# Prompt attention: the scores of the causal branches stay in PSUM, and the copy of their unmasked part is left out

**Trace summary.** One profiled execution on the slowest core, in us unless ns is written; L12 is line 12 of the kernel. 1 busy time (PEld: TensorE's weight loads), 2 busy tenths in 40 slices (PEclk: granted clock), 3 DMA queues, 4 the chain that ended last, 5 costly groups with the idle time before them and its releaser, 6 DMA issues.

```text
span 1853.8 us, 29151 instructions
## 1 busy us (share of the span) xinstructions
PE 1756.3 (95%) x12051; PEld 1596.6 (86%) x12051; DVE 806.4 (43%) x1467; ACT 633.0 (34%) x1095; POOL 107.6 (6%) x137
## 2 busy tenths in 40 slices
PE   3999998999999998999799999999979899999998
PEld 2888887999999998998677687787749899999998
DVE  2777788234323345344578811111135533323332
ACT  1666665222133312224245531222121433112220
POOL 0000000000000000000500031122000000000000
PEclk9999998999999999999669965555569999999999
DMA  9233230454353542332220073455213123322331
GB/s 308 92 120 153 110 118 24 144 161 151 115 176 126 174 136 79 116 110 87 79 65 1 1 196 117 124 158 158 65 46 91 57 87 92 104 68 82 88 110 64
DMA packets 183230, 201.78 MB, mean 109 GB/s; under 512 B 9750, under 2 KB 166909, under 8 KB 180413
## 3 DMA queue, kind: packets, MB, share of 16 engines
q1 hardware_dynamic: 167109, 111.10, 20.1%
q0 software_dynamic: 11680, 89.10, 14.1%
q10 hardware_dynamic: 4352, 0.34, 0.2%
HBM read 195.29 MB, written 31.40 MB: 122 GB/s over the span
## 4 chain that ended last, share of the span: by engine, by line
PE 85%; DMA 5%; DVE 5%; ACT 2%; SPq 1%; issue 1%; POOL 0%; ACTq 0%; DVEq 0%; POOLq 0%; PEldq 0%
PE PS L771 18%; PE PS L773 17%; PE PS L772 17%; PE PS L1107 7%; PE PS L732 3%; PE PS L734 3%; PE PS L733 3%; PE PS L718 3%; PE PS L1035 2%; PE PS L1003 2%; PE PS L1081 2%; PE PS L1017 1%; DMA BIG<-in_cache_slc_kv,IXS 1%; DMA BIG<-in_cache_dil_kv 1%; PE PS L1065 1%
## 5 line engine op out<-in xcount | busy, mean ns | idle before, releaser
L771 PE MATMUL PS<-HNH,WHI 128*128 128x272 f32 x1408 | 408.6, 290 | 7.3 <-DVE HNL L1553 6.3
L772 PE MATMUL PS<-HNL,WHI 128*128 128x272 f32 x1408 | 406.6, 289 | 0.0
L773 PE MATMUL PS<-HNH,WLO 128*128 128x272 f32 x1408 | 406.0, 288 | 0.0
L1185 ACT ACTIVATE WHI<-WR 128x1024 fp32r<-128x1024 f32 (+3 forms) x144 | 164.6, 1152 | 326.7 <-DMA WR<-in_ffn_in 129.0
L771 PEld LDWEIGHTS PS<-HNH,WHI 128*128 128x128 f32 x1408 | 266.8, 189 | 9.9 <-issue 7.2
L773 PEld LDWEIGHTS PS<-HNH,WLO 128*128 128x128 f32 x1408 | 267.4, 190 | 0.0
L772 PEld LDWEIGHTS PS<-HNL,WHI 128*128 128x128 f32 x1408 | 267.3, 190 | 0.0
L1481 DVE TENSOR_TENSOR WLO<-WR,WHI 128x1024 fp32r<-128x1024 f32 (+3 forms) x144 | 192.4, 1343 | 162.8 <-ACT WHI L1185 161.9
L1489 DVE TENSOR_TENSOR PT<-PS,PT 64x512 fp32r<-64x512 f32 x256 | 176.3, 689 | 60.0 <-ACT PT L1192 57.2
L771 PE MATMUL PS<-HIDH,WHI 128*128 128x272 f32 x704 | 202.4, 287 | 0.0
L773 PE MATMUL PS<-HIDH,WLO 128*128 128x272 f32 x704 | 202.4, 287 | 0.0
(11 more groups left out here) (309 smaller groups left out, 2661.7 us busy)
## 6 DMA issues: line engine op xcount, KB each, us to landing
WR<-in_ffn_in SPq DMA_DIRECT2D x88, 512.0 KB, 3.7
WR<-in_ffn_out SPq DMA_DIRECT2D x32, 704.0 KB, 4.6
out_dil_s<-in_cache_dil_kv POOLq DMA_DIRECT2D x8, 2044.0 KB, 9.3
WR<-in_w_in SPq DMA_DIRECT2D x14, 648.0 KB, 5.6
BIG<-in_cache_dil_kv SPq DMA_DIRECT2D x8, 512.0 KB, 6.3
WR<-in_cache_dil_kv SPq DMA_DIRECT2D x8, 512.0 KB, 6.0
WR<-in_w_out SPq DMA_DIRECT2D x8, 512.0 KB, 3.9
out_dil_s<-in_cache_dil_kv POOLq DMA_DIRECT2D x8, 508.0 KB, 5.4
```

The lines of the kernel that those rows point to most:

```text
L771: pe.matmul(out, a[0], b[0], start=first, stop=False)
L772: pe.matmul(out, a[0], b[1], start=False, stop=False)
L773: return pe.matmul(out, a[1], b[0], start=False, stop=last)
L1185: act.activation(WHI[:, sl, 0:n], RAW[:, sl, 0:n], ACT.Copy).then_inc(w_hi, 1)
```

**Starting point.**

| what | value |
|---|---|
| three timed runs | 1867.40, 1872.62, 1876.16 us (median 1872.62) |
| the profiled execution | 1855.64 us, span 1853.8 us |
| mean granted TensorE clock over the span | 0.896 |
| busy over the span | PE 1756.3 us (95%), PEld 1596.6 us (86%), DVE 806.4 us (43%), ACT 633.0 us (34%) |
| the stage that the change touches | 921.4 us (first L1775 and L1003) to 1073.3 us (last L1856) |

**Task.**

```python
def masked_softmax(s, mask, axes):
    s = jnp.where(mask, s, -jnp.inf)
    m = jnp.max(s, axis=axes, keepdims=True)
    e = jnp.exp(s - m)
    den = jnp.sum(e, axis=axes, keepdims=True)
    p = e / jnp.where(den > 0, den, 1.0)
...
    # nsa(): per head, with gates g0, g1, g2
    return gates[..., 0:1] * o_cmp + gates[..., 1:2] * o_slc + gates[..., 2:3] * o_win
...
    # dilated_group(): a query attends to itself and to distances d, 2d, ..., w behind it
    s = jnp.einsum('bqhd,bqkhd->bhqk', qb, kg).astype(jnp.float32) * SCALE
    p, lse = masked_softmax(s, valid[None, None], (-1,))
```

**Change tried.** In the sparse units the scores no longer go to SBUF ahead of the exponential. The mask of the diagonal tile is added in place in PSUM, the maxima are taken from PSUM (two reductions, one for each branch, since the two lie in different banks), the exponential reads PSUM and writes `SB`. The plain copy is gone. In exchange a bank that held a branch of a sparse unit may only be written again when the exponentials of that whole unit are done, so `scores` waits for `pa["exp"]` instead of `pa["sev"]` there. The dilated units are as before.

```diff
+        unit_of = [u for u, U in enumerate(units) for _ in U["br"]]
...
                     if B >= 3:
-                        pe.wait_ge(pa["sev"], B - 2)
+                        before = unit_of[B - 3]
+                        if units[before]["nsa"]:
+                            pe.wait_ge(pa["exp"], before + 1)
+                        else:
+                            pe.wait_ge(pa["sev"], B - 2)
...
-                    last = act.activation(SB[:, u % 3, x, 0:n], SB[:, u % 3, x, 0:n], ACT.Exp,
+                    src = PS[:, (U["s0"] + x) % 3, 0:n] if U["nsa"] else SB[:, u % 3, x, 0:n]
+                    last = act.activation(SB[:, u % 3, x, 0:n], src, ACT.Exp,
...
-                    if n:
+                    if n and not U["nsa"]:
                         src, dst = PS[:, B % 3, 0:n * P], s[:, 0:n * P]
-                        if b["off"] is None:
-                            V.tensor_copy(dst, src)
-                        else:
...
-                    V.tensor_tensor(s[:, n * P:(n + 1) * P], PS[:, B % 3, n * P:(n + 1) * P], const(b["diag"]),
+                    own = PS[:, B % 3, n * P:(n + 1) * P]
+                    V.tensor_tensor(own if U["nsa"] else s[:, n * P:(n + 1) * P], own, const(b["diag"]),
                                     ALU.add).then_inc(pa["sev"], 1)
...
                 if U["nsa"]:
-                    link(V.tensor_reduce(MX[:, u % 3, 0:2], SB[:, u % 3, 0:2, 0:(i + 1) * P], AX.X, ALU.max))
+                    for x in range(2):
+                        ins = V.tensor_reduce(MX[:, u % 3, x:x + 1], PS[:, (U["s0"] + x) % 3, 0:(i + 1) * P], AX.X, ALU.max)
+                    link(ins)
```

More of the change, by code:

```diff
@@ L1802, in lift @@
                     s = SB[:, u % 3, x, :]
-                    if n:
+                    if n and not U["nsa"]:
                         src, dst = PS[:, B % 3, 0:n * P], s[:, 0:n * P]
-                        if b["off"] is None:
-                            V.tensor_copy(dst, src)
-                        else:
-                            m = const(b["off"]).unsqueeze(1).to_broadcast([P, n, P])
-                            V.tensor_tensor(dst.rearrange("p (j c) -> p j c", c=P),
-                                            src.rearrange("p (j c) -> p j c", c=P), m, ALU.add)
-                    V.tensor_tensor(s[:, n * P:(n + 1) * P], PS[:, B % 3, n * P:(n + 1) * P], const(b["diag"]),
+                        m = const(b["off"]).unsqueeze(1).to_broadcast([P, n, P])
+                        V.tensor_tensor(dst.rearrange("p (j c) -> p j c", c=P),
+                                        src.rearrange("p (j c) -> p j c", c=P), m, ALU.add)
+                    own = PS[:, B % 3, n * P:(n + 1) * P]
+                    V.tensor_tensor(own if U["nsa"] else s[:, n * P:(n + 1) * P], own, const(b["diag"]),
                                     ALU.add).then_inc(pa["sev"], 1)
```

**Forecast.** The stage was taken as bound by TensorE's work in fixed order, so its waits count: 1.2 + 1.7 + 1.05 + 0.4 + 1.6 + 0.5 + 0.4 = 6.9 us on 1872.62 gives 1879.5 us, range 1873 to 1888.

**After the run.** About level: a run takes 0.39% more time than it did.

Before: 1872.87 us (median of 12 runs, 1867.40 to 1879.19). After: 1880.05 us (12 runs, 1873.25 to 1885.31). The ratio is **1.0039, 95% interval 1.0022 to 1.0056**: 4 to 10 us slower. Repeated runs can see the difference, though it is about the 0.5% that the prediction took as the least that can be told. The forecast was 1879.5 us.

A forecast was written before the change was run, and what follows sets the result against it.

The forecast's parts named there:

- Mechanism: Scores' second branch waits for the previous unit's exponentials, delaying TensorE's later work; VectorE's saved 15.2 us of copies is mostly hidden.
- Tile 1, 4 x 0.43 = 1.7: Four rounds of tile 1: the second branch of the scores starts 0.43 us late in each, 1.7 us.
- Tile 2, 1.05: Rounds of tile 2: three waits of 0.21 us and one of 0.42 at the dilated unit's scores, 1.05 us.
- Tile 3, 0.4: Tile 3: sparse rounds unchanged, only the round with the dilated unit's scores waits, 0.41 us.
- Tile 0 and the first of tile 1, 6 x 0.2 = 1.2: Four rounds of tile 0 and the first two of tile 1, at half clock: 0.2 us each, 1.2 us.
- The start, 1.6: Stage start: unit 1's second branch waits for unit 0's exponentials, so TensorE's first transpose comes 1.6 us later.
- Boundary 2 to 3, 0.4: Boundary to tile 3: 0.4 us lost, taken between 0 and 0.8, since the copies saved there are longer.
- Boundary 1 to 2, 0.5: Boundary to tile 2: second branch 0.79 us late, a copy of 0.42 gone, 0.13 added: 0.5 us lost.
- VectorE in PSUM, taken at the floor: Additions written into PSUM cost the same 0.28 us as into SBUF; the ceiling is half as much again.
- VectorE's busy time, near 112 us: Sign that the forecast is right: VectorE's busy time in the stage falls from 124.0 to near 112 us.
- Rival 2, the clock: New pauses lower TensorE's clock, adding 4 to 8 us, about 1886 us; chance 0.13, with 0.01 for near 80 us.

The follow-up runs named there:

- experiment 1: Kernel before with only the new waits of scores for the unit's exponentials, copies, reductions and exponentials still through SBUF: 1882.29 us, ratio to before 1.0038.
- experiment 2: Kernel before with the 36 plain copies left out and nothing in their place, so stale numbers are read: 1871.37 us, ratio to before 0.9994.
- experiment 3: Kernel after, but each branch's bank is released by its own exponential, not by the whole unit's: 1873.84 us, ratio to before 0.9997.
- experiment 5: Kernel after with its release per unit, but tile 0's sparse units go through SBUF as before: 1876.44 us, ratio to before 1.0012.
- experiment 8: Kernel after, unchanged, run again for a second profile: 1883.16 us, one execution.
- experiment 4: Kernel after with a release per branch, and tile 0's sparse units through SBUF with the old release: 1873.10 us, ratio to before 0.9997.
- experiment 6: Kernel after with one more wait: the first branch of scores also waits for all exponentials of the unit before; 1897.2 us, ratio to before 1.0131.

**Why the prediction was right.**

- **Mechanism: right.** The second branch of `scores` waits for the unit's exponentials, everything of TensorE stands behind it, and VectorE's relief buys nothing. Experiments 1 to 3 show it from three sides: the wait alone gives 1.0038, the relief alone 0.9994, PSUM operands with an earlier release 0.9997. That the forecast came within 0.6 us of the measured median is partly luck, since the interval is 3 us wide to either side. The stage itself grew by 7.9 us against a sum of 6.9: nearly every term was a little low.
- **Tile 1, 4 x 0.43 = 1.7:** 1.87 measured, 0.47 a round. The semaphore's 0.05 was right, and so was the 0.11 for starting again; whether that is the weight load, as the sum has it, is not shown. Two parts erred against each other. The branch was due earlier than halfway: the sum put it at 967.62, and the trace has it at 967.55, 0.07 earlier (as much in the other tiles: 1001.91 and 1043.00 against 1001.97 and 1043.07). The exponentials from PSUM were better than taken: they end 0.85 us after the scores start and not 0.92, 0.07 and not 0.04. Together 0.43 + 0.07 - 0.03 = 0.47.
- **Tile 2, 1.05:** 1.20, from 0.24 and 0.46 a round against 0.21 and 0.42. **Tile 3, 0.4:** 0.51, the dilated unit's round 0.45 and the sparse rounds 0.02 each, so "unchanged" held within what the sum allows.
- **Tile 0 and the first of tile 1, 6 x 0.2 = 1.2:** 1.13 + 0.33 = 1.46. At the clock of 0.50 a round costs 0.28, since the restart is slower there too: the second matmul of a run starts 0.37 behind the first (935.27 to 935.64), and those of a longer run are 0.21 apart, so 0.16.
- **The start, 1.6:** 1.79 (926.97 - 921.40 = 5.57 before, 929.42 - 922.06 = 7.36 after). The predicted chain is there link by link: the exponentials of unit 0 end at 925.20, the scores start at 925.26, VectorE reduces at 926.42, and the transpose follows.

```profile
925.00 0.20 ACT L1350 ACTIVATION_READ_ACCUMULATOR BIG<-PS,SM 128x1 f32 x1
...
925.26 1.22 PE L1009 MATMUL PS<-QTR 64*128 64x128 f32 x4 [1.53 <-issue]
...
926.42 0.49 DVE L1822 TENSOR_REDUCE SM<-PS 128x1 f32<-128x128 f32 x2
...
929.42 0.69 PE L1023 MATMUL PS<-CO,BIG 128*128 128x128 f32 x2 [0.62 <-DVE BIG L1850]
```

  The trace calls the 1.53 "issue", but experiments 1 and 5 show what it is: with the wait it comes, and with tile 0 as before it is gone.
- **Boundary 2 to 3, 0.4:** 0.40 at the same clock (experiments 5 and 8). **Boundary 1 to 2, 0.5: not measured, and in keeping with an estimate.** Both profiles of before had the dip of the earlier trace rows there (15.82), after had none (15.12) or a longer one (18.40), so no pair of these two at the same clock exists. A dip as long as that of before cost after 18.86 - 17.50 = 1.36 us at the other boundary; without it before would have taken some 14.5 here, and the loss would be near 0.7. That is an estimate from these figures. The part that the copies give back is measured: 0.34 us (experiment 2), against the 0.42 of the sum. The stall on VectorE's chain did shrink, as the sum assumed.
- **VectorE in PSUM, taken at the floor: near it.** The addition into PSUM took 298 ns (48 of them) against 284 into SBUF (24), the reduction of 512 columns 686 against 676 from SBUF. The exponential of 512 took 684 from PSUM and 707 from SBUF, and its read of the sum 205 against 187. The gain of a unit is thus a few hundredths of a microsecond, 0.06 in the rounds of tile 1 above. From the groups by form, after:

```profile
L1816 DVE TENSOR_TENSOR PS<-PS,CO 128x128 f32<-128x128 f32 x48 | 13.9, 298 | 23.7 <-PE PS L1009 23.4
...
L1350 ACT ACTIVATION_READ_ACCUMULATOR BIG<-PS,SM 128x1 f32 x48 | 9.8, 205 | 0.0
...
L1350 ACT ACTIVATE BIG<-PS,SM 128x512 f32<-128x512 f32 x12 | 8.1, 684 | 0.0
L1822 DVE TENSOR_REDUCE SM<-PS 128x1 f32<-128x512 f32 x12 | 7.7, 686 | 0.2
...
L1816 DVE TENSOR_TENSOR BIG<-PS,CO 128x128 f32<-128x128 f32 x24 | 6.8, 284 | 2.2 <-PE PS L1009 1.9
...
L1350 ACT ACTIVATION_READ_ACCUMULATOR BIG<-BIG,SM 128x1 f32 x24 | 4.5, 187 | 0.0
```

- **VectorE's busy time, near 112 us:** 114.8. The copies gave back less than the 15.2 us of their own row: leaving them out takes 11.2 us off VectorE's busy time (experiment 2, 113.1 us from 918.83 to 1075.28, against 124.3 before), and most of the gap is an overlap of records: a copy's ends 967.82 + 0.29 - 968.02 = 0.09 us behind the start of the addition that follows it, 3.2 us for 36. The reductions added 21.3 - 19.7 = 1.6 us and the additions into PSUM 48 x 0.014 = 0.7; none of it is on the path of the rounds.
- **Rival 2, the clock:** dips of the kind that it describes happen, but in before as well as after, and in experiments 2 to 4, where no round waits for its scores. The pauses of 0.2 us in the rounds leave the clock at 1.00 (after, 986 to 1024, and experiment 5, 1022 to 1078). Whether the late or long dips of after are more frequent than those of before, two profiles of each don't settle; the measured ratio leaves at most 1.0056 - 1.0037 = 0.2%, some 3.6 us, beyond the sum. The mean clock over the span, which is there for every timed run, has a median of 0.892 in the twelve of after, and 0.893 in the wait alone against 0.891 in the 34 of before that ran with it, so a lasting drop is not in sight. Experiments 1 to 4 all had a dip at the boundary 2 to 3, and neither profile of before had one; what brings it there is not shown.

**What to carry to other kernels.**

Taking work off an engine with 82% busy time in a stage is worth nothing if another engine's fixed order sets the pace; what counts is what the edit does to that engine's waits. When an operand stays in PSUM instead of being copied out, its bank is held until its last reader, so compare the end of that reader with the start of the matmul that wants the bank, round by round: here, in tile 1, the reader ended 0.31 us behind that start, with 0.05 more for the semaphore and 0.11 for the restart, and 13 rounds of the stage lost 0.24 to 0.48 us each. If the reader handles several banks, let it free each one on its own; that alone took the loss in the rounds back here, from 1.0039 to 0.9997, though not the 1.4 us at the start.

**What the runs showed of the hardware.**

- The rise from 1.2 to 2.4 GHz in tile 1 came at different places. The first round of tile 1 begins (at its first `tevac` copy) 0.2 us behind the rise in the first profile of before (963.44 and 963.2), and nearly at it in its second and in the first of after (965.4 and 967.3); but the rise came 1.5 us behind that point in the second profile of after (968.6), 5.5 in the wait alone (975.2) and 6.1 with the copies left out (966.9), though the latter's rounds of tile 0 are those of before. A later rise stretches what falls under it: the first round of tile 1 took 5.45 us in experiments 1 and 2 and 3.23 before. TensorE had no idle time ahead of the rise, early or late (busy 3.00 of 3 us from 961 to 964 before, 10.00 of 10 from 962 to 972 in the wait alone).
- Short falls to 1.2 GHz came around the compressed branch's small matmuls (64 rows by 31 columns) at the tile boundaries, at one boundary in one execution and at the other or at both in the next. In the kernel after they cost 1.36 us (18.86 against 17.50 at the boundary 2 to 3) and 3.28 (18.40 against 15.12 at the boundary 1 to 2). One fall came elsewhere, inside a round of tile 3 of experiment 6, the only kernel with pauses of 0.8 us ahead of the scores of every sparse unit.
- A stage that no kernel here changed, 300 us long with TensorE busy 92 to 95% of it at a mean clock of 0.53 to 0.55, varied by 14 us between two executions of the same kernel. Matmuls of 256 columns that follow each other start 0.22 us apart at the high clock, and the second of a run 0.32 behind the first, so a break costs 0.11 us beyond the idle time. Below some 10 us, only the medians and the rounds at equal clock say anything.
